# Two more weight slots for the experts, kept in the work area, and another order of work within a pair of experts

**Trace summary.** How to read it: one execution, slowest core, us unless ns; L and a number is a source line. 1 busy time by engine, 2 the same in 40 slices (tenths; PEclk the granted TensorE clock), 3 DMA queues, 4 the chain that set the end, 5 groups by cost and what they waited for, 6 DMA issues and landing times.

```text
span 1866.7 us, 19798 instructions
## 1 busy us (share of the span) xinstructions
PE 1729.7 (93%) x8260; PEld 1200.5 (64%) x8260; DVE 580.2 (31%) x999; ACT 374.6 (20%) x722; POOL 41.5 (2%) x62
## 2 busy tenths in 40 slices
PE   7999899999999899999999969999989998699997
PEld 5678798784678789785877544434368764444342
DVE  1335541221253462112134642111133354411113
ACT  2212411111212311110233420101013333110101
POOL 0020000000011000000001000000000000000000
PEclk9999899899999999899999979999989998799999
DMA  7233221233323312143724227999963150499995
GB/s 291 91 135 136 90 79 58 90 121 133 126 100 136 131 50 91 46 152 115 281 81 124 94 91 300 423 426 427 428 262 136 49 179 13 152 426 426 426 428 236
DMA packets 27171, 353.73 MB, mean 189 GB/s; under 512 B 3264, under 2 KB 3456, under 8 KB 6080
## 3 DMA queue, kind: packets, MB, share of 16 engines
q1 hardware_dynamic: 24320, 338.70, 45.6%
q0 software_dynamic: 2752, 13.64, 2.1%
HBM read 347.81 MB, written 1.05 MB: 187 GB/s over the span
## 4 chain that ended last, share of the span: by engine, by line
PE 87%; DVE 7%; ACT 4%; issue 1%; DMA 1%; DVEq 0%; ACTq 0%; SPq 0%
PE to_scalar L665 54%; PE to_vector L665 32%; ACT work L1297 1%; PE to_scalar L673 1%; DVE x L2291 1%; DVE x L2294 1%; DMA param<-in_param_a 1%; ACT work L1307 1%; ACT work L1717 1%; ACT work L1309 0%; ACT work L1320 0%; ACT work L1659 0%; DVE work L1778 0%; DVE small L1788 0%; PE to_vector L673 0%
## 5 line engine op out<-in xcount | busy, mean ns | idle before, releaser
L665 PE MATMUL to_scalar<-xT,weights 128*128 128x256 f32 (+1 forms) x2848 | 633.5, 384 | 4.6 <-DVEq L2096 2.8
L665 PEld LDWEIGHTS to_scalar<-xT,weights 128*128 128x128 f32 (+1 forms) x2848 | 537.3, 190 | 94.2 <-issue 6.8
L665 PE MATMUL to_vector<-weights,work 128*64 128x512 f32 (+1 forms) x1024 | 288.2, 600 | 8.5 <-DVE work L2164 5.2
L665 PEld LDWEIGHTS to_vector<-weights,work 128*64 128x64 f32 (+1 forms) x1024 | 104.7, 152 | 183.1 <-issue 171.9
L665 PE MATMUL to_vector<-work 128*128 128x128 f32 (+8 forms) x1120 | 178.9, 341 | 26.7 <-ACTq L1569 10.1
L665 PE MATMUL to_scalar<-weights,work 128*64 128x512 f32 x768 | 171.2, 595 | 10.2 <-ACTq L1719 8.2
L665 PEld LDWEIGHTS to_vector<-work 128*128 128x128 f32 (+3 forms) x1120 | 125.5, 186 | 80.2 <-issue 48.2
L1297 ACT ACTIVATE work<-to_scalar 128x512 f32<-128x512 f32 (+2 forms) x142 | 84.7, 597 | 417.1 <-PE to_scalar L665 396.2
L665 PEld LDWEIGHTS to_scalar<-weights,work 128*64 128x64 f32 x768 | 54.5, 137 | 112.8 <-issue 98.8
L665 PE MATMUL to_scalar<-weights,xT 128*128 128x256 f32 (+1 forms) x320 | 98.4, 466 | 0.0
L1717 ACT ACTIVATE work<-to_scalar 128x512 f32<-128x512 f32 (+1 forms) x64 | 34.8, 544 | 277.6 <-PE to_scalar L665 229.3
(11 more groups left out here) (237 smaller groups left out, 1192.2 us busy)
## 6 DMA issues: line engine op xcount, KB each, us to landing
weights<-in_stream SPq DMA_DIRECT2D x156, 2048.0 KB, 10.4
weights<-in_stream SPq DMA_DIRECT2D x2, 1920.0 KB, 14.2
work<-work POOLq DMA_DIRECT2D x16, 192.0 KB, 6.2
weights<-in_stream SPq DMA_DIRECT2D x2, 1328.0 KB, 9.6
const<-in_const_b POOLq DMA_DIRECT2D x1, 2312.0 KB, 15.3
const<-in_const_a POOLq DMA_DIRECT2D x1, 2048.0 KB, 9.4
work<-in_ln_g POOLq DMA_DIRECT2D x4, 512.0 KB, 15.1
work<-in_ln_b POOLq DMA_DIRECT2D x4, 512.0 KB, 17.4
```

The lines of the kernel that those rows point to most:

```text
L665: ins = nc.tensor.matmul(out, lhsT, rhs, start=start, stop=stop)
```

**Old kernel.**

- time, median of 3 runs: 1871.14 us (1870.8 to 1873.39)
- the profiled execution: its time / its span: 1868.54 us / 1866.7 us
- TensorE products (PE) busy: 1729.7 us, 93% of the span
- VectorE / ScalarE busy: 580.2 us, 31% / 374.6 us, 20%
- weight stream (queue q1): 338.70 MB, 45.6% of 16 DMA engines' span
- chain that ended last: PE 87%, DVE 7%, ACT 4%, issue 1%, DMA 1%

**Task.**

```python
def _hier_moe(x, w_group, b_group, w_expert, b_expert, w1, w3, w2):
    ...
    g_w = jnp.take_along_axis(jax.nn.softmax(g_logits, -1), g_sel[:, None], axis=-1)
    ...
    top_logit, top_idx = lax.top_k(e_in_group, TOP_K)
    gate = jax.nn.softmax(top_logit, -1) * g_w
    ...
    def expert_block(args):
        xb, e = args
        h = jax.nn.silu(xb @ w1[e]) * (xb @ w3[e])
        return h @ w2[e]

    ys = lax.map(expert_block, (xs, chunk_expert)).reshape(n_slots, d)
    ys = ys * slot_gate[:, None].astype(ys.dtype)
    return jax.ops.segment_sum(ys, slot_tok, num_segments=n_tok + 1)[:n_tok]

def second_block(x, w_in, b_forget, g_cq, g_ckv, w_uq, w_ukv, g_head, w_out, ln1_g, ln1_b,
    for l in range(DEPTH):
        h = _mixing(x, w_in[l], b_forget[l], g_cq[l], g_ckv[l], w_uq[l], w_ukv[l], g_head[l], w_out[l])
        x = _layernorm(alpha * x + h, ln1_g[l], ln1_b[l])
        m = _hier_moe(x.reshape(bsz * seq, d), w_group[l], b_group[l], w_expert[l], b_expert[l],
                      w1[l], w3[l], w2[l]).reshape(bsz, seq, d)
        x = _layernorm(alpha * x + m, ln2_g[l], ln2_b[l])
    return x
```

**Modification.** The stream keeps its order. While it carries weights of experts, two more slots are in the rotation, both in the work area: one at element 9216 of each partition, where the rotated q and k of the dilated attention and part of the latent projections lie during the mixing (a semaphore says when they have been read), one at 4096, where the output of the attention and k and v lie. The work area is laid out anew for that. Rows are picked for four experts in one go, every second pair, with 256 columns per product instead of 128. The order of a pair on TensorE becomes: w1, w3, transposes of the gates, the left half of adding back, transposes of the hidden rows, the right half of adding back, the rows of the next four experts (every second pair), w2. ScalarE and VectorE follow that order.

```diff
+X1_AT, X2_AT = 9216, 4096
 
+def slot_plan(loads):
+
+    order, extras, plan = list(range(NSLOT)), [NSLOT, NSLOT + 1], []
+    held, begun = False, 0
+    for _, _, pieces in loads:
+        expert = pieces[0][0] in ("w1_2", "w3_2", "w2_2")
+        if expert and not held:
+            order = [extras[0]] + order + [extras[1]]
+        if held and not expert:
+            order = [i for i in order if i < NSLOT]
+        held = expert
+        slot = order.pop(0)
+        plan.append(slot)
+        order.append(slot)
+    return plan
+
+
...
+        nth = [slot_of[:i + 1].count(slot_of[i]) for i in range(len(loads))]
+
+        def slot_flat(i):
+            rows, w, _ = loads[i]
+            slot = slot_of[i]
+            at = (X1_AT, X2_AT)[slot - NSLOT] if slot >= NSLOT else 0
+            return (slots[slot] if slot < NSLOT else work_t)[:, at:at + rows * w]
+
         def slot_view(i):
-            rows, w, _ = loads[i]
-            return slots[i % NSLOT][:, 0:rows * w].rearrange("p (k n) -> p k n", k=rows)
+            return slot_flat(i).rearrange("p (k n) -> p k n", k=loads[i][0])
 
 
...
+        mq_rot = wb_.take(4, T)
+        wb_.at = lora + 6 * T
         early = wb_.at
         sbqk, sbv = wb_.take(4, T), wb_.take(NT, 256)
...
-        wb_.at = phase_b
+        assert lora + 1024 == X1_AT + SLOT and stick == X2_AT + 2048
+        wb_.at = 0
         ymoe = wb_.take(NT, D)
-        hh = [wb_.take(4, T) for _ in range(2)]
+        wb_.at = X2_AT + SLOT
         sq_scr = wb_.take(D)
-
+        wb_.at = X1_AT + SLOT
         placed, gated = wb_.take(NT, EXPERTS * CAP), wb_.take(NT, EXPERTS * CAP)
-        x_turned = wb_.take(2, KD * P)
+        x_turned = [wb_.take(KD * 2 * P), xT_t[:, :]]
+        hh_at = wb_.at
         h_silu, h_rows, h_turned = wb_.take(2, 512), wb_.take(2, 512), wb_.take(2, 512)
         y_out, gates_turned = wb_.take(2, D), wb_.take(2, T)
+        most_moe = wb_.at
+        wb_.at = hh_at
...
 
-                if i >= NSLOT:
-                    sp_.wait_ge(slot_used, i - NSLOT + 1)
-                sp_.dma_start(slots[i % NSLOT][:, 0:rows * w], a["stream"][i, :, 0:rows * w]).then_inc(weights_in[i % NSLOT], 16)
+                slot = slot_of[i]
+                if nth[i] > 1:
+                    sp_.wait_ge(slot_used, max(k for k in range(i) if slot_of[k] == slot) + 1)
+                if slot >= NSLOT and slot not in slot_of[i - 2 * NSLOT:i]:
+                    sp_.wait_ge(sem_spare[slot - NSLOT], 1 if nth[i] == 1 else 2)
+                sp_.dma_start(slot_flat(i), a["stream"][i, :, 0:rows * w]).then_inc(weights_in[slot], 16)
 
 
...
 
-                    def pair_rows(pair):
-
-                        for ring, k0 in ((sring, 0), (vring, 4)):
+                    def duo_rows(duo):
+
+                        for q in range(4):
+                            ring = (sring, vring)[q % 2]
                             bank = ring.fill(pe)
-                            for i in range(4):
+                            for i in range(2):
+                                k = 2 * q + i
                                 for t in range(NT):
-                                    mm(bank[:, i * P:(i + 1) * P], x[:, t, (k0 + i) * P:(k0 + i + 1) * P],
-                                       placed[:, t, pair * P:(pair + 1) * P], t == 0, t == NT - 1,
-                                       ring.full if i == 3 and t == NT - 1 else None)
+                                    mm(bank[:, i * 2 * P:(i + 1) * 2 * P], x[:, t, k * P:(k + 1) * P],
+                                       placed[:, t, duo * 2 * P:(duo + 1) * 2 * P], t == 0, t == NT - 1,
+                                       ring.full if i == 1 and t == NT - 1 else None)
 
...
                             w = weights()
                             for k in range(4):
                                 for i in range(2):
-                                    at = (4 * half + k) * P + CAP * i
-                                    mm(bank[CAP * i:CAP * i + CAP, :], x_turned[:, pair % 2, at:at + CAP], w[:, 4 * i + k, :],
+                                    at = (4 * half + k) * 2 * P + (pair % 2) * P + CAP * i
+                                    mm(bank[CAP * i:CAP * i + CAP, :], x_turned[pair // 2 % 2][:, at:at + CAP], w[:, 4 * i + k, :],
                                        half == 0 and k == 0, half == 1 and k == 3,
                                        ring.full if half == 1 and k == 3 and i == 1 else None)
                             used()
 
-                    def combine(pair):
-
-                        pe.wait_ge(sem_gates_turned, c(sem_gates_turned))
-                        for cc, ready in ((0, sem_y_left), (1, sem_y_right)):
-                            pe.wait_ge(ready, c(ready))
-                            for t in range(NT):
-                                bank = vring.fill(pe)
-                                mm(bank, gates_turned[:, pair % 2, t * P:(t + 1) * P],
-                                   y_out[:, pair % 2, cc * 512:(cc + 1) * 512], inc=vring.full)
+                    def combine(pair, cc):
+
+                        if cc == 0:
+                            pe.wait_ge(sem_gates_turned, c(sem_gates_turned))
+                        ready = (sem_y_left, sem_y_right)[cc]
+                        pe.wait_ge(ready, c(ready))
+                        for t in range(NT):
+                            bank = vring.fill(pe)
+                            mm(bank, gates_turned[:, pair % 2, t * P:(t + 1) * P],
+                               y_out[:, pair % 2, cc * 512:(cc + 1) * 512], inc=vring.full)
 
                     pe.wait_ge(sem_placed, placed_before + 1)
-                    pair_rows(0)
+                    duo_rows(0)
                     pe.wait_ge(sem_placed, placed_before + 2)
                     for pair in range(PAIRS):
-                        pe.wait_ge(sem_rows_turned_s, c(sem_rows_turned_s))
-                        pe.wait_ge(sem_rows_turned, c(sem_rows_turned))
+                        if pair % 2 == 0:
+                            pe.wait_ge(sem_rows_turned_s, c(sem_rows_turned_s))
+                            pe.wait_ge(sem_rows_turned, c(sem_rows_turned))
                         pair_hidden(sring, pair)
-                        if pair:
-                            combine(pair - 1)
                         pair_hidden(vring, pair)
-                        if pair + 1 < PAIRS:
-                            pair_rows(pair + 1)
-                        pe.wait_ge(sem_h_rows, c(sem_h_rows))
-                        bank = sring.fill(pe)
-                        for i in range(4):
-                            tr(bank[:, i * P:(i + 1) * P], h_rows[:, pair % 2, i * P:(i + 1) * P], ident,
-                               sring.full if i == 3 else None)
                         if pair == 0:
                             pe.wait_ge(sem_gated, c(sem_gated))
                         bank = sring.fill(pe)
                         for t in range(NT):
                             tr(bank[:, t * P:(t + 1) * P], gated[:, t, pair * P:(pair + 1) * P], ident,
                                sring.full if t == NT - 1 else None)
+                        if pair:
+                            combine(pair - 1, 0)
+                        pe.wait_ge(sem_h_rows, c(sem_h_rows))
+                        bank = sring.fill(pe)
+                        for i in range(4):
+                            tr(bank[:, i * P:(i + 1) * P], h_rows[:, pair % 2, i * P:(i + 1) * P], ident,
+                               sring.full if i == 3 else None)
+                        if pair:
+                            combine(pair - 1, 1)
+                        if pair % 2 and pair + 1 < PAIRS:
+                            duo_rows(pair // 2 + 1)
                         pe.wait_ge(sem_h_turned, c(sem_h_turned))
                         for ring in (sring, vring):
                             w = weights()
...
                                     mm(bank[CAP * i:CAP * i + CAP, :], h_turned[:, pair % 2, at:at + CAP], w[:, 4 * i + k, :],
                                        k == 0, k == 3, ring.full if k == 3 and i == 1 else None)
                             used()
-                    combine(PAIRS - 1)
+                    combine(PAIRS - 1, 0)
+                    combine(PAIRS - 1, 1)
                     make_up(pe, c, start, (), filled=(vring, sring))
 
 
...
-                        moved(x_turned[:, 0, 0:512], 512, sem_rows_turned_s)
+                        def duo_in(duo):
+
+                            for q in (0, 2):
+                                bank = sring.take(act)
+                                A(x_turned[duo % 2][:, q * 512:(q + 1) * 512], bank, ACT.Copy).then_inc(sring.empty, 1)
+                                act.wait_ge(sring.empty, c(sring.empty))
+                            act.sem_inc(sem_rows_turned_s, 1)
+                            c(sem_rows_turned_s)
+
+                        duo_in(0)
```

(58 more changed lines are left out.)

**Forecast.** PE was taken as the limit in the experts' stage, with the weight stream almost level. An estimated 0.8 us a pair made 13 us for the 16 pairs of two layers, giving 1858 us, range 1850 to 1865.

**Effect.** Run time went down by 0.61%.

The changed kernel takes 1860.55 us (median of 4 runs, 1858.99 to 1861.44) against 1871.49 us before: a ratio of 0.9939, with a 95% interval of 0.9922 to 0.9956. That is 10.9 us less, where 13 us were forecast, and inside the stated range.

A forecast was written before the change was run, and what follows sets the result against it.

The forecast's parts named there:

- That TensorE's order and not the weight stream set the pace before: Experts' stage: PE, busy 39.49 of 40 us, is the limit, though the weight stream fills the DMA engines at 425 GB/s.
- The gain per pair: Experts' stage on PE: three savings together estimated at 0.8 us off a pair of 29.54 us.
- the wait for ScalarE: PE idle ahead of w2 while ScalarE empties the turned rows; adding back fills it, saving 0.51 us a pair.
- the saved switches between half-width and full-width products: PE, each pair: two switches go, estimated 0.2 us each; splitting adding back by transposes gives part of that back.
- The rows for four experts: Picking rows on PE: with 256 columns per load the columns set the pace, an estimated 0.2 us less per pair.
- What the slots are worth: Weight stream: two loads' lead, 9.9 us, covers a 7 us shortfall a layer; without it most gain is lost.
- The total: Both layers' experts' stages: 0.8 us a pair over 16 pairs, 13 us less.
- The strongest way to the other side: Each layer's start: first product 3.7 us late, first loads 4.9 us late, stream the limit; about 1878 us; slower: 0.04.

**Why the prediction was right, and which of its terms were off.**

The kernel became faster because adding back the previous pair's results now runs on TensorE while ScalarE empties the transposed rows for w2, and because w1 and w3 run in one go: by the trace 0.76 and 0.16 us of a pair of experts that took 29.54 us. With the rows picked for two experts as before, so that this order and the slots were all that was left of the change, the kernel took 1856.55 us, against 1871.11 us before; the two stages were 14.6 us shorter in the trace, against 14.1 us for the whole change. The two slots are the condition: with that order alone, on four slots, the kernel took 1881.80 us, 0.5% more than before. No run changed one of the two parts of the order alone, so their shares rest on the trace.

That TensorE's order and not the weight stream set the pace before: right. The stream filled the DMA engines at 425 GB/s, and yet the two more slots put alone into the kernel before left it at 1868.98 us, a ratio of 0.9996 (0.9984 to 1.0007), with the pair at 29.53 us. The Trainium skill, "DMA: Bandwidth & Descriptors", section "Where 436 GB/s comes from", gives a ceiling of 435 GB/s for the ports of SBUF on which the DMA engines write. The traces agree: 425 and 430 GB/s over 40 us of the experts' stages of the kernels before and after. The same section has loads from HBM bound at about 358 GB/s a core, half of what it gives for a stack; in this kernel, which runs on one core, these 425 and 430 GB/s were measured, and the measurement decides. Here the share told that the stream was at its own limit; whether anyone waited for it was to be read from the waits of the engine that uses it.

The gain per pair: forecast 0.8 us, measured 1.09 us. The trace parts it: transposes, adding back and the wait for ScalarE took 4.96 us and take 4.2 us (0.76 less, of which 0.51 is the wait); w1 and w3 in one go take 13.83 us instead of 13.99 (0.16); the rows of a pair 3.50 us instead of 3.67 (0.17). In the kernel before, w1 and w3 stood apart, with adding back (1653.33) between them:

```profile
1646.36 7.04 PE L665 MATMUL to_scalar<-weights,work 128*64 128x512 f32 x32
...
1656.96 7.09 PE L665 MATMUL to_vector<-weights,work 128*64 128x512 f32 x32
```

The term that was too small is the saved switches between half-width and full-width products. Next to 0.51 us for the wait and 0.2 us for the rows, the forecast of 0.8 us left them some 0.1 us, because I had let the interleaving give part of them back. The trace shows 0.41 us beside wait and rows (0.25 and 0.16).

The rows for four experts: forecast as 0.2 us a pair of gain, 3 us in all. In steady state 0.17 us was measured, but it is paid back at the start of each stage. There the first w1 product comes 3.4 and 4.4 us later than before; most of that returns, as the first pair then has no rows to pick, but that pair also waits 1.3 us with nothing to fill the time. Compared with the same order and rows for two experts, the first w2 product comes 0.6 and 0.95 us later, and the rest of the stage is 0.6 and 0.5 us shorter. The forecast had that delay only in the way to the slower side. With rows for two experts the stages were 230.72 and 230.41 us, with rows for four 230.73 and 230.89 us: nothing is left of this term.

What the slots are worth: the forecast said that the faster pairs would outrun the weight stream by 7 us a layer, that the two slots, filled before the stage, cover this, and that without them most of the gain would be lost. In the changed kernel the six slots were full before the first w1 product of the first layer (the stream stood still from 1120 to 1134 us), and PE waited for no weights in either stage. The direction was right and the size too small. With the change on four slots the kernel took 1901.30 us, 30 us more than before and 41 us more than with six; the stages were 21.2 and 18.2 us longer. I had set the average pace of the stream against the average pace of PE. But the new order uses six loads in a row, one in 3.46 us, and then none for 4 to 11 us, and with four slots the stream pauses after the long gaps (share 0.85 over 20 us) and is too slow while six loads are used in a row. With rows for two experts, and so no gap of 11 us, four slots still cost 25 us (1881.80 against 1856.55 us): 8.9 us in the first layer's stage, near the forecast, and 14.1 us in the second's, for a reason that stays open.

The total: 13 us forecast, 14.1 us measured in the stages, 10.9 us in the time. That these lie so close is in part luck: the order brought more than forecast, 14.6 us in the stages against some 10 us, and the rows for four experts nothing instead of 3 us. Besides, in the profiled executions the stretch between the two stages became 2.4 us longer, though no work was added there. The two kernels with short stages both show 257.4 to 257.5 us for it, the four others 255.1 to 255.4. It can be seen in one stretch of the mixing, where the same products ran at a granted clock of 0.73 to 0.75 over two windows of 10 us, against 1.00 and 0.83 before; that the shift of the phases causes this is argued, not shown.

The strongest way to the other side that the forecast named was a first product later by 3.7 us, for the rows of four experts, and a first load late by 4.9 us, for the new semaphores, in each layer, with the stream again the limit, at about 1878 us. The late load did not happen: PE waits for no weights in the changed kernel's stages. The later product did, and mostly came back as told above. The price does not follow from the two delays: they make 17 us over two layers, which is 1875 us on top of the forecast and 1888 us on top of the time before.

**What to carry to other kernels.**

Before you add buffers, look at whether the consumer waits: here the transfer queue was at 100% with no wait behind it, and two more buffers alone were worth nothing. But count buffers by the longest run of uses and the longest pause between them, not by averages alone: an order that is 3.7% faster per pair for the engine needed two more buffers, and on the old number it made the kernel slower than it had been. And try the parts of a change apart: one part of this one, the rows for four experts, brought nothing and made the need for buffers worse (1901.30 against 1881.80 us on four slots).

**What the runs showed of the hardware.**

Three waits of 2 us on PE were each followed by a slower product. In the kernel with the changed order on four slots, PE waited 2.07 us for weights, and the product after it took 5.35 us, the same kind after that 3.60 us (start, length, engine, line, operation, and in brackets the idle time before and what ended it):

```profile
1290.41 5.35 PE L701 MATMUL to_scalar<-weights,work 128*64 128x512 f32 x16 [2.07 <-DMA weights<-in_stream]
1295.59 3.60 PE L701 MATMUL to_vector<-weights,work 128*64 128x512 f32 x16
```

The granted clock of that stretch, from the windows of the same kernel, is 0.68 where it is 1.00 before and after (the third figure from the end of each line):

```profile
1284.60:1290.40 5.80, 3.65 (x16) 1.26 (x16) 0.69 (x1) 0.00 (x0) 0.00 (x0) 1.00 0.98 415
1290.40:1295.70 5.30, 5.29 (x18) 1.74 (x20) 0.00 (x0) 0.00 (x0) 0.00 (x0) 0.68 1.02 436
1295.70:1299.00 3.30, 3.30 (x18) 0.89 (x14) 0.00 (x0) 0.60 (x1) 0.00 (x0) 1.00 0.97 412
```

So the 2.07 us of waiting were followed by 1.75 us more in the product behind it; the first layer's stage shows three such products (8.78 us instead of 7.04, and twice 5.35 instead of 3.60), each right behind a wait of 2.02 to 2.07 us. The Trainium skill, "TensorE: Matmul & The Clock Gate", section "Part 1: The HAM clock gate", gives the engine's clock two levels, 1.2 GHz when idle and 2.4 GHz when busy. The trace agrees: in windows of 0.5 us the granted clock is 1.00 from 1290.5 to 1291.0 and 0.50 from 1293.0 to 1294.5, so 0.68 over the product is part of the time at half speed.

Products also came out slower in the stretch between the stages of the changed kernel: four records took 2.07 us there and 1.13 us before, the projection behind them 17.00 us instead of 15.77.

```profile
1441.99 2.07 PE L701 MATMUL to_vector<-work,const 4*128 4x256 f32 x4
1443.98 17.00 PE L701 MATMUL to_scalar<-xT,weights 128*128 128x256 f32 x64
```

Nothing waits there; the granted clock was 0.73 from 1435 to 1445 and 0.75 from 1445 to 1455, and 0.50 all the time from 1440 to 1449. PE was busy throughout, in the products of 4 and 64 rows just before it fell. Why it fell there is not shown.
